# Front stages packed into 44 steps instead of 56, and expert indices and gates regrouped by way of memory

## What was changed

The spacing of the fronts goes from 24 + 32 to 22 + 22 slots, so seven fronts end at slot 347 in place of 431; the dense part begins at slot 349 and still ends at slot 752, so that its 288 ticks are spread over 403 slots in place of 319. For tiles 1 to 5 the copies of 32x32 blocks are gone: indices and gates are stored to memory as they are, and nine loads per tile bring them back, one of them plain and eight in runs of 128 bytes that do the regrouping. Tiles 1 to 5 take their picks in the order that `ordered` gives, and the multiplication with the gates reads them with a stride. Five kept sets of indices and gates become two, and the dense tiles have a buffer of their own.

```diff
@@ -50,12 +50,12 @@
 CHUNKS = 40
 GATES_CHUNK = 39
 FRONT_STAGES = 58
-STAGE_SLOTS = 24
-CHUNK_SLOTS = 32
+STAGE_SLOTS = 22
+CHUNK_SLOTS = 22
 GATHERED = 6
 DENSE = TILES - GATHERED
 DT = DENSE * P
-KEPT = 5
+LOADS = 9
 HALF_KEYS = NKEYS // 2
 TOKENS = 8
 GROUPS = DT // TOKENS
@@ -1162,7 +1162,7 @@
                     act.activation(destination(g), groups[g % 4][:, :], ACT.Copy).then_inc(group_copied, 1)
 
 
-def attend_and_retrieve(nc, h1_dram, h2_dram, peer_u, peer_uT, peer_v, out, tables, kept):
+def attend_and_retrieve(nc, h1_dram, h2_dram, idx_dram, gates_dram, peer_u, peer_uT, peer_v, out, tables, kept):
 
 
 
@@ -1186,9 +1186,11 @@
         v_ring = sb("v_ring", [P, V_RING, D], F32)
         spread_w = sb("spread_w", [P, V_RING, QUAD], F32)
         comb = sb("comb", [P, QUAD], F32)
-        idx_v = sb("idx_v", [P, KEPT, PICKS], mybir.dt.int32)
-        gates_v = sb("gates_v", [P, KEPT, PICKS], F32)
-        idx = sb("idx", [P, KEPT, PICKS], mybir.dt.int32)
+        idx_v = sb("idx_v", [P, 2, PICKS], mybir.dt.int32)
+        gates_v = sb("gates_v", [P, 2, PICKS], F32)
+        idx = sb("idx", [P, 2, PICKS], mybir.dt.int32)
+        idx_out = sb("idx_out", [P, PICKS], mybir.dt.int32)
+        dense_picks = sb("dense_picks", [P, DENSE, 3, PICKS], F32)
         act_u = sb("act_u", [P, 2, TOPK], F32)
         gelu_v = sb("gelu_v", [P, 2, TOPK], F32)
         w_v = sb("w_v", [P, 2, TOPK], F32)
@@ -1236,6 +1238,7 @@
         v_used = sem("v_used")
         acc_copied = sem("acc_copied")
         h2_stored, h2_loaded = sem("h2_stored"), sem("h2_loaded")
+        picks_stored, picks_loaded = sem("picks_stored"), sem("picks_loaded")
         dense_loaded, dense_turned, dense_ready = sem("dense_h2_loaded"), sem("dense_turned"), sem("dense_ready")
         picks_ready, picks_turned, picksT_ready = sem("picks_ready"), sem("picks_turned"), sem("picksT_ready")
         hot_step, hot_ready = sem("hot_step"), sem("hot_ready")
@@ -1311,6 +1314,10 @@
             b, j = i // HALF_KEYS, i % HALF_KEYS
             return b * HALF_TICKS + GROUP_TICKS + (j if j < 2 else 2 * j - 2) + late
 
+        def ordered(t, n):
+
+            return n if t == 0 else n % SIDE * QUAD + n // SIDE
+
         def lagged(t, s, n):
 
             return (t, s, n - LAG) if n >= LAG else (t - 1, 1 - s, PICKS + n - LAG)
@@ -1337,6 +1344,25 @@
 
                     sp.wait_ge(y3_ready, turn)
                     sp.dma_start(out[t], source).then_inc(y3_stored, 16)
+
+                def store_picks(f):
+                    sp.wait_ge(idx_ready, f + 2)
+                    sp.dma_start(idx_dram[f], idx_out[:, :]).then_inc(picks_stored, 16)
+                    sp.wait_ge(gates_ready, f + 2)
+                    sp.dma_start(gates_dram[f], gexp[:, :, :].rearrange("p h k -> p (h k)")).then_inc(picks_stored, 16)
+
+                def load_picks(t):
+
+                    sp.wait_ge(picks_stored, 32 * t)
+                    if t >= 2:
+                        sp.wait_ge(v_used, PICKS // SIDE * (t - 1))
+                    sp.dma_start(idx[:, t % 2, :], idx_dram[t]).then_inc(picks_loaded, 16)
+                    for r in range(SIDE):
+                        rows, cols = slice(r * QUAD, (r + 1) * QUAD), slice(r * QUAD, (r + 1) * QUAD)
+                        sp.dma_start(idx_v[rows, t % 2, :].rearrange("p (c b) -> p c b", c=SIDE),
+                                     idx_dram[t][:, cols].rearrange("(c p) b -> p c b", c=SIDE)).then_inc(picks_loaded, 16)
+                        sp.dma_start(gates_v[rows, t % 2, :].rearrange("p (c b) -> p c b", c=SIDE),
+                                     gates_dram[t][:, cols].rearrange("(c p) b -> p c b", c=SIDE)).then_inc(picks_loaded, 16)
 
                 def load_uT(i):
                     if i == 0:
@@ -1373,7 +1399,14 @@
                             load_h2(1)
                         if f == TILES - 1:
                             load_dense_h2()
+                    f = (slot - FIRST_LATE) // SPAN
+                    if 1 <= f < GATHERED and slot == begins(f + 1):
+                        store_picks(f)
+                        if f == 1:
+                            load_picks(1)
                     t, n = slot // PICKS - 1, slot % PICKS
+                    if t >= 0 and n == LAG + 4 and t + 2 < GATHERED:
+                        load_picks(t + 2)
                     if t >= 0 and n == LAG + 8:
                         store_y3(t, t + 1, h2[:, t % 2, :])
                         if t + 2 < GATHERED:
@@ -1401,23 +1434,23 @@
                     if t == 0 and n in (0, FIRST_HEADS * TOPK):
                         pool.wait_ge(idx_ready, 1 if n == 0 else 2)
                     elif n == 0:
-                        pool.wait_ge(idx_ready, t + 2)
+                        pool.wait_ge(picks_loaded, 16 * LOADS * t)
+                    at = ordered(t, n)
                     if g >= U_RING:
                         pool.wait_ge(dot_done, g - U_RING + 1)
                     pool.indirect_dma_start(out=u_ring[:, g % U_RING, :], out_offset=None, in_=peer_u,
-                                            in_offset=bass.IndirectOffsetOnAxis(ap=idx[:, t % KEPT, n:n + 1], axis=0)
+                                            in_offset=bass.IndirectOffsetOnAxis(ap=idx[:, t % 2, at:at + 1], axis=0)
                                             ).then_inc(u_landed[g % U_RING], 16)
 
                 def gather_v(t, s, n):
                     g = PICKS * t + n
                     if t == 0 and n in (0, FIRST_HEADS * TOPK):
                         pool.wait_ge(idx_v_ready, 1 if n == 0 else 2)
-                    elif n == 0:
-                        pool.wait_ge(idx_v_ready, t + 2)
+                    at = ordered(t, n)
                     if g >= V_RING:
                         pool.wait_ge(v_used, (g - V_RING) // SIDE + 1)
                     pool.indirect_dma_start(out=v_ring[:, g % V_RING, :], out_offset=None, in_=peer_v,
-                                            in_offset=bass.IndirectOffsetOnAxis(ap=idx_v[:, t % KEPT, n:n + 1], axis=0)
+                                            in_offset=bass.IndirectOffsetOnAxis(ap=idx_v[:, t % 2, at:at + 1], axis=0)
                                             ).then_inc(v_landed[g % V_RING], 16)
 
                 def body(t, s):
@@ -1527,11 +1560,10 @@
                             last = pe.transpose(to[:, k * P:(k + 1) * P], dense_h2[:, e, k * P:(k + 1) * P], ident[:, :])
                     last.then_inc(dense_turned, 1)
                     pe.wait_ge(picks_ready, DENSE)
-                    for w, kind in enumerate((idx_v, gates_v, idx)):
+                    for w in range(3):
                         for e in range(DENSE):
                             at = D + w * DT + e * P
-                            last = pe.transpose(wide[:, at:at + P], kind[:, (GATHERED + e) % KEPT, :].bitcast(F32),
-                                                ident[:, :])
+                            last = pe.transpose(wide[:, at:at + P], dense_picks[:, e, w, :], ident[:, :])
                     last.then_inc(picks_turned, 1)
 
                 def choose(b, q):
@@ -1778,11 +1810,18 @@
                 def weigh(t, s, h):
 
                     dve.wait_ge(gelu_done, PHEADS * t + h + 1)
-                    if h == 0 or (t == 0 and h == FIRST_HEADS):
-                        dve.wait_ge(gates_ready, 1 if t + h == 0 else t + 2 if h == 0 else 2)
+                    if t == 0 and h in (0, FIRST_HEADS):
+                        dve.wait_ge(gates_ready, 1 if h == 0 else 2)
+                    elif h == 0:
+                        dve.wait_ge(picks_loaded, 16 * LOADS * t)
                     if PHEADS * t + h >= 2:
                         dve.wait_ge(diag_ready, PICKS * t + TOPK * (h - 1))
-                    dve.tensor_tensor(w_v[:, h % 2, :], gelu_v[:, h % 2, :], gates_v[:, t % KEPT, h * TOPK:(h + 1) * TOPK],
+                    if t == 0:
+                        gates = gates_v[:, 0, h * TOPK:(h + 1) * TOPK].rearrange("p (b c) -> p b c", c=SIDE)
+                    else:
+                        gates = gates_v[:, t % 2, :].rearrange("p (c b) -> p b c", c=SIDE)[:, h * SIDE:(h + 1) * SIDE, :]
+                    dve.tensor_tensor(w_v[:, h % 2, :].rearrange("p (b c) -> p b c", c=SIDE),
+                                      gelu_v[:, h % 2, :].rearrange("p (b c) -> p b c", c=SIDE), gates,
                                       ALU.mult).then_inc(w_ready, 1)
 
                 def norm_stats(x, which, step, at):
@@ -1881,8 +1920,8 @@
                     rows = [half * PHEADS + h for half in range(2) for h in hs]
                     quarter = rows[c % 4 * len(rows) // 4:(c % 4 + 1) * len(rows) // 4]
                     side = (c - 21) % 2
-                    kept_at = f % KEPT
-                    ihalf = (idx_v[:, kept_at, :].bitcast(F32), gates_v[:, kept_at, :])
+                    dense_at = max(f - GATHERED, 0)
```

(23 more changed lines are left out.)

## The computation

```python
def peer_ffn(h, w_q, sub_keys, u, v):
    q = (h @ w_q).reshape(bsz, s, PEER_HEADS, 2, PEER_HALF)
    scores = jnp.einsum('bshpd,pkd->bshpk', q, sub_keys)
    s_top, i_top = lax.top_k(scores, PEER_TOPK)
    cand = (s_top[..., 0, :, None] + s_top[..., 1, None, :]).reshape(bsz, s, PEER_HEADS, 256)
    best, c_idx = lax.top_k(cand, PEER_TOPK)
    i1 = jnp.take_along_axis(i_top[..., 0, :], c_idx // PEER_TOPK, axis=-1)
    i2 = jnp.take_along_axis(i_top[..., 1, :], c_idx % PEER_TOPK, axis=-1)
    expert = i1 * PEER_N_KEYS + i2
    gates = jax.nn.softmax(best, axis=-1)
...
        act = jnp.einsum('bthkd,btd->bthk', u[eb], xb)
        w = gb * jax.nn.gelu(act, approximate=False)
        return jnp.einsum('bthk,bthkd->btd', w, v[eb])
```

## Baseline

| | before |
|---|---|
| median of three runs | 4093.49 us (4091.04 to 4095.99) |
| the profiled execution, time / span | 4097.86 / 4096.0 us |
| TensorE busy | 3143.7 us (77%) |
| VectorE busy | 2199.6 us (54%) |
| GpSimd busy | 1915.4 us (47%) |
| DMA | 1075.96 MB, mean 263 GB/s |
| gathers (q0) | 805.40 MB |
| first dot product of the gathered tiles | 1352.0 us |
| first choose matmul of the dense part | 2725.4 us |

### Profiler output for the unedited kernel

How to read it: one execution, slowest core, us unless ns; L and a number is a source line. 1 busy time by engine, 2 the same in 40 slices (tenths; PEclk the granted TensorE clock), 3 DMA queues, 4 the chain that set the end, 5 groups by cost and what they waited for, 6 DMA issues and landing times.

```text
span 4096.0 us, 39428 instructions
## 1 busy us (share of the span) xinstructions
PE 3143.7 (77%) x13938; PEld 1967.7 (48%) x13938; DVE 2199.6 (54%) x4634; ACT 839.9 (21%) x2473; POOL 1915.4 (47%) x1592
## 2 busy tenths in 40 slices
PE   8999968998797174645546364559999999999994
PEld 5778856565474031312223031237555568655551
DVE  2350047676301859586776968687334348343334
ACT  1320124232111121221221221222111112111112
POOL 1342200000000667777777777664565554555555
PEclk8999989999898586767768676757999996999997
DMA  2322242121060799999999989985999995999998
GB/s 77 131 92 88 91 168 70 51 68 60 17 242 6 283 335 331 332 332 338 322 344 329 344 314 352 357 285 201 409 409 409 407 409 185 379 409 409 409 409 306
DMA packets 313627, 1075.96 MB, mean 263 GB/s; under 512 B 33248, under 2 KB 56672, under 8 KB 311792
## 3 DMA queue, kind: packets, MB, share of 16 engines
q0 software_dynamic: 221184, 805.40, 52.7%
q1 hardware_dynamic: 92272, 268.36, 17.3%
HBM read 1037.46 MB, written 36.18 MB: 262 GB/s over the span
## 4 chain that ended last, share of the span: by engine, by line
PE 30%; DMA 12%; DVE 12%; POOL 10%; issue 4%; ACT 1%; POOLq 0%; DVEq 0%; ACTq 0%
PE small L1561 7%; DMA u_ring<-in_u_dram,idx 7%; PE wide L1573 6%; PE acc L1451 6%; DMA v_ring<-in_v_dram,idx_v 5%; POOL v_ring L1419 5%; POOL u_ring L1407 5%; PE small L1549 3%; PE small L1505 3%; PE wide L1490 3%; DVE u_ring L1773 3%; PE wide L1476 1%; PE wide L1515 1%; DVE work L1974 1%; DVE work L1969 1%
## 5 line engine op out<-in xcount | busy, mean ns | idle before, releaser
L1407 POOL DMA_INDIRECT u_ring<-in_u_dram,idx x768 | 860.7, 1121 | 1235.8 <-DVE idx L1979 791.0
L1773 DVE CUSTOM_DVE_ANT_0 u_ring<-u_ring,h 128x1024 f32<-128x1024 f32 x768 | 932.0, 1221 | 687.2 <-DMA u_ring<-in_u_dram,idx 682.7
L1419 POOL DMA_INDIRECT v_ring<-in_v_dram,idx_v x768 | 904.7, 1178 | 523.4 <-PE acc L1451 312.0
L1451 PE MATMUL acc<-v_ring,spread_w 128*32 128x512 f32 x3072 | 525.0, 816 | 654.8 <-DMA v_ring<-in_v_dram,idx_v 619.2
L1451 PEld LDWEIGHTS acc<-v_ring,spread_w 128*32 128x32 f32 x3072 | 104.4, 133 | 1003.6 <-issue 901.3
L1561 PE MATMUL small<-pwq 128*128 128x256 f32 x2048 | 472.1, 384 | 1.6 <-ACT memory_tables L1698 1.6
L1573 PE MATMUL wide<-pwq,memory_tables 128*128 128x512 f32 x1024 | 464.5, 597 | 0.0
L1561 PEld LDWEIGHTS small<-pwq 128*128 128x128 f32 x2048 | 390.0, 192 | 123.3 <-issue 74.8
L1573 PEld LDWEIGHTS wide<-pwq,memory_tables 128*128 128x128 f32 x1024 | 192.4, 190 | 219.6 <-issue 214.9
L1641 ACT ACTIVATE spread_w<-comb,w_v 128x32 f32<-128x32 f32 x768 | 194.1, 311 | 252.3 <-PE acc L1451 174.3
L692 PE MATMUL mix_bank<-w_out,mixT 128*128 128x512 f32 x512 | 226.2, 598 | 2.4 <-ACT mixT L882 2.4
(11 more groups left out here) (286 smaller groups left out, 4172.1 us busy)
## 6 DMA issues: line engine op xcount, KB each, us to landing
pwq<-in_uT_dram SPq DMA_DIRECT2D x128, 512.0 KB, 9.0
pwq<-in_v_dram SPq DMA_DIRECT2D x128, 512.0 KB, 6.8
w_nat<-in_w_nat_dram SPq DMA_DIRECT2D x6, 2048.0 KB, 8.9
nat_dram<-stage SPq DMA_DIRECT2D x48, 256.0 KB, 2.2
u_ring<-in_u_dram,idx POOLq DMA_INDIRECT x768, 6.7
v_ring<-in_v_dram,idx_v POOLq DMA_INDIRECT x768, 6.6
scanT_dram<-stage SPq DMA_DIRECT2D x22, 512.0 KB, 2.9
w_tr<-in_w_tr_dram SPq DMA_DIRECT2D x18, 512.0 KB, 4.0
```

Source lines behind the costliest of these rows:

```text
L1407: pool.indirect_dma_start(out=u_ring[:, g % U_RING, :], out_offset=None, in_=peer_u, in_offset=bass.IndirectOffsetOnAxis(ap=idx[:, t % KEP ...
L1419: pool.indirect_dma_start(out=v_ring[:, g % V_RING, :], out_offset=None, in_=peer_v, in_offset=bass.IndirectOffsetOnAxis(ap=idx_v[:, t % K ...
L1451: last = pe.matmul(acc[c * QUAD:(c + 1) * QUAD, half * 512:(half + 1) * 512], spread_w[:, slot, :], v_ring[:, slot, half * 512:(half + 1) ...
L1773: dve.tensor_tensor_reduce(out=row, in0=row, in1=h2[:, s, :], scale=1.0, scalar=0.0, op0=ALU.mult, op1=ALU.add, accum_out=act_u[:, (n // T ...
```

## Forecast, written ahead of the run

VectorE was taken to pace the fronts' chunks, GpSimd's issue roughly the stages, DMA engines the streaming; about 170 us saved and 186 us added gave 4109 us, range 4060 to 4150.

## Timing with the edit

Slower: a run takes 1.1% more time than it did.

The changed kernel took 4140.4 us (median of 7; 4125.3 to 4149.0) against 4093.3 us of the kernel before (median of 8; 4087.1 to 4097.5). The ratio is 1.0113, with a 95% interval of 1.0096 to 1.0130: slower by about 47 us.

The account below looks back on a forecast made before the run.

Parts of the forecast that it names:

- The bytes of the slots added to the streaming: Dense streaming: some 75 added slots, each 1.05 MB or 2.56 us at 409 GB/s, add 191 us together.
- a steadier DMA: Dense part: steadier DMA gives back perhaps 13 us of the added time.
- The nine slots added to the two choose runs: Choose runs, DMA at 198 GB/s and TensorE the limit: nine added slots cost about 8 us.
- The risk that TensorE loses its clock: Streaming: pauses could cost TensorE its granted clock of 0.99 and add more time; no size given.
- Ten slots fewer and no copies: Chunks, paced by VectorE: 20 us saved in each of fronts 1 to 5, 13 us in fronts 6 and 7.
- Two slots fewer in the stages: Stages of the fronts: each slot gives back about 2.6 us, roughly GpSimd's issue pace; 37 us over seven fronts.
- The copies: Chunks of fronts 1 to 5: removing the two sets of copies from VectorE gives back 7.2 us per front.
- The loads in runs of 128 bytes: Loads that replace the copies: they add small descriptors, for which the forecast put nothing down.
- The rival: Fronts shrink nearly in proportion to slots as waits go too: some 225 us saved, near 4055 us; faster by over 0.2%: 0.3.

## Afterwards

### Why the prediction came out right in direction and short in size

The main cause, outright: the change moves 84 gather slots out of the fronts into the dense part, where DMA bandwidth was used up already. The dense part grew by 180.4 us, the fronts shrank by only 139.1 us, and the kernel became about 47 us slower. With a quarter of the streamed bytes left out the changed kernel took 4061.0 us and the kernel before 4064.5 us: the dense part got 72 us shorter in the first and 28 us in the second, and the difference was gone.

The forecast was 4109 us: 170 us saved in the fronts, 186 added in the dense part. Its steps, one by one:

- The bytes of the slots added to the streaming count in full, at 409 GB/s, less 13 us for a steadier DMA, 178 us: right. The two runs of streaming went from 1049.4 to 1228.7 us, 179 us more. The DMA engines ran at 407 GB/s after the change, and TensorE fell from 98% busy to 89%. The Trainium skill, in "DMA: Bandwidth & Descriptors", section "Where 436 GB/s comes from", puts the ceiling of a core's 16 engines at 435 GB/s; the traces here flatten at 409 to 410, slice after slice, so the measured plateau is the figure to use.
- The nine slots added to the two choose runs cost 8 us: too much. The choose runs took 224.2 us before and 225.4 after, each with some six dot products more.
- The risk that TensorE loses its clock when it pauses in the streaming: the granted clock did go from 0.99 to 0.94-0.96 there, but with less to stream the dense part got 72 us shorter at a clock of 0.96 to 0.97, so that the clock was no bound. It was in the fronts that a lower clock cost time, and there the forecast had no term for it.
- Ten slots fewer and no copies make the chunks 20 us shorter (13 us where there were no copies), 126 us in all: the direction was right, the size low. They went from 98.3 to 76.6 us, 152 us over seven fronts. A slot in the chunks cost more than its dot product of 1.3 us, namely 1.9 us (the chunks of the changed code took 95.4 us with 32 slots and 76.6 with 22), because VectorE also waited for gathered rows there; in 2071 to 2173 us of the trace before it was idle for 10 of 102 us, and after the change for less than 1 of 77. With VectorE full, six slots fewer gave back 1.15 us each.
- Two slots fewer in the stages give back 2.6 us each, roughly the pace at which GpSimd issues, 37 us in all: this is the step that failed. The stages went from 82.8 to 84.2 us, that is +10 us over seven fronts in place of -37. The pace of the gathers did not set their length. They are bound by a chain of their own: attention scores, values, queries and key scores on TensorE, 14.3 + 14.6 + 12.7 + 3.4 us for their longest pieces, each behind the one before. With 28 slots in the stages and 16 in the chunks the stages still took 84.9 us, and that kernel took 4092.3 us, 44 to 48 us less than with 22 + 22. And the chain ran at a lower clock: its same 320 matmuls kept TensorE busy for 66.4 us in place of 63.6, at a granted clock of 0.85 in place of 0.88, and it took 1.5 us longer. With the old spacing and otherwise the changed code the figures were 62.8 us, 0.89 and 78.1 us.
- The copies are worth 7.2 us in each of five fronts: they were not. With the copies removed at the old spacing the kernel took 4075.2 us, about 13 us less than before; with the copies put back at the new spacing it took 4137.6 us, level with the changed kernel. There they fill time in which VectorE waits for the next front's scores and values.
- The loads in runs of 128 bytes cost nothing that can be put down: with the way through memory alone the kernel was 0.3% faster, so loads and stores cost less than the copies had; their own cost was not measured alone. The Trainium skill, in "DMA: Bandwidth & Descriptors", section "Specifications", asks for at least 512 bytes for line rate; with eight such loads per tile no run here shows that penalty by itself.
- The rival, in which the fronts shrink nearly in proportion to their slots, by some 225 us: they did not. The chunks, with 31% fewer slots, got 22% shorter, because their waits for rows went; the stages did not get shorter.

Taken together, in the profiled pair: 139 us saved where the forecast had 170, 180 us added where it had 186, and 3 us in the tail, which makes +44 us where it had +16. Of the 31 us missing in the fronts 8 are the later start that the change did not cause and 47 are the stages, while 26 came back because the chunks gave more than forecast. That the time lay within the stated range is luck in part: had the chunks given only what was forecast, it would have been about 4166 us, above the range's end at 4150. What made TensorE idle for some 6 us before the attention scores, and so where its clock fell, no run isolates; the copies put back left it as it was (66.4 us busy, 81.9 us for the chain).

### What to carry to other kernels

Before work is moved from one stage to another, ask what a unit of it costs in each: a slot was nearly free in stages bound by a serial chain, cost 1.2 to 1.9 us in chunks bound by VectorE, and about 2.4 us where DMA bandwidth was used up (179 us for some 75 slots). A stretch that doesn't change when its slots are thinned out is the place to put more of them, not fewer. Thinning out can also leave an engine idle just before its part of the chain, and here that part then ran at a lower clock: compare the busy time of the same instructions before and after. And a high busy share does not make each operation critical: look at what the next stage waits for at the moment when the operation runs.

### What the runs showed of the hardware

- Gathers of 4 KB rows together with streams of 512 KB blocks level off at 409 to 410 GB/s. A gather of 128 rows took 15.7 us from issue to landing (median, 2850 to 4000 us of the kernel before), against 6.2 us in the fronts.
- A VectorE copy of a 32x32 block took 0.18 to 0.44 us, so that 32 of them, for 128 KB in all, took 7.2 us; the same regrouping by eight small DMA loads and a plain one held the issuing queue for about 0.43 us each (0.32 the plain one), and at the old spacing the kernel with them in place of the copies was 13 us faster.
- TensorE's granted clock, of which 1.00 is 2.4 GHz and 0.50 is 1.2 GHz, was 0.58 in the chunks of one front after (2022 to 2099 us), where TensorE was busy 22.65 of 77 us, and 0.99 and 0.94 in the streaming before and after.
- The same 320 matmuls of a front's stages kept TensorE busy for 63.1 us at a mean granted clock of 0.89 and for 66.8 us at 0.85. The attention scores began at 0.73 to 0.76 where TensorE had been idle for 5.6 to 6.6 us before them, and at 1.00 where it had been idle for 1.2 us.
